# A differential-attention encoder layer on one core: the second map's weights are scaled on ScalarE instead of VectorE

### What does this kernel compute?

```
s1 = q1 @ k1.T * scale + bias
s2 = q2 @ k2.T * scale + bias
a  = softmax(s1) - lam * softmax(s2)
o  = a @ v
```

### What does the change do?

A new step `W n` is put into ScalarE's list behind the exponential M n, and C n on VectorE loses its scaling instruction. VectorE still forms the factor and still makes the sum, and waits for ScalarE between the two. W 7 stands at the start of the next head's turn, where C 7 stands on VectorE, and after the fourth head ahead of the first gate product's step.

```diff
-ACT_TURN = steps("q0 O0 k0 T7 q1 AV1 k1 O1 v0 X0 M0 v1 T0 X1 M1 h0 T1 X2 M2 h1 T2 X3 M3 T3 X4 VT0 M4 c1 AV0 T4 X5 M5 "
-                 "T5 X6 M6 b1 T6 X7 M7")
+ACT_TURN = steps("W7 q0 O0 k0 T7 q1 AV1 k1 O1 v0 X0 M0 W0 v1 T0 X1 M1 W1 h0 T1 X2 M2 W2 h1 T2 X3 M3 W3 T3 X4 VT0 M4 W4 c1 "
+                 "AV0 T4 X5 M5 W5 T5 X6 M6 W6 b1 T6 X7 M7")
-FROM_LAST_HEAD = steps("C7 O0 N0 N1 N2 N3 E0 T7 AV1 O1 N4 N5 N6 N7 E1")
+FROM_LAST_HEAD = steps("C7 W7 O0 N0 N1 N2 N3 E0 T7 AV1 O1 N4 N5 N6 N7 E1")
...
+                    elif kind == "W":
+                        blk = i * QB + (n if n < 7 else -1)
+                        act.wait_ge(combine, blk * 3 + 2)
+                        nc.scalar.activation(e[1][:], e[1][:], ACT.Copy, scale=weight2).then_inc(combine, 1)
...
+            last_turn("W7")
...
                         vec.tensor_scalar(weight2, recip[:, 1:2], neg_lam, None, ALU.mult).then_inc(combine, 1)
-                        dve.wait_ge(combine, blk * 3 + 2)
-                        vec.tensor_scalar(e[1][:], e[1][:], weight2, None, ALU.mult).then_inc(combine, 1)
                         dve.wait_ge(combine, blk * 3 + 3)
```

### What did one profiled run look like?

The page is one execution under the profiler, slowest core; times in us unless marked ns, Lnnn a source line. Parts: engine busy times, 40 slices in busy tenths (PEclk is TensorE's granted clock), DMA queues, the critical chain, the costliest instruction groups (busy, mean ns, idle before and its releaser), DMA issues.

```text
span 1406.0 us, 17135 instructions
## 1 busy us (share of the span) xinstructions
PE 1373.2 (98%) x6209; PEld 1114.7 (79%) x6209; DVE 993.9 (71%) x1415; ACT 599.2 (43%) x929; POOL 111.5 (8%) x73
## 2 busy tenths in 40 slices
PE   7999999999999999999999989999999999999998
PEld 6778778777777778788788868888888878888876
DVE  7786886886899754577374898676664677775566
ACT  6544544544544444501243443333333444454453
POOL 0000000000000000000000223333333000000000
PEclk9999999999999999999999999999999999999999
DMA  5111101101111333355621245444445955336333
GB/s 184 45 31 31 37 24 30 45 16 44 30 38 60 105 113 112 113 160 167 241 93 43 92 133 194 146 147 157 149 151 204 383 162 163 98 115 213 95 109 135
DMA packets 141613, 162.02 MB, mean 115 GB/s; under 512 B 6829, under 2 KB 88938, under 8 KB 141418
## 3 DMA queue, kind: packets, MB, share of 16 engines
q1 hardware_dynamic: 135392, 148.14, 32.6%
q10 hardware_dynamic: 6154, 13.01, 2.4%
HBM read 114.98 MB, written 46.14 MB: 115 GB/s over the span
## 4 chain that ended last, share of the span: by engine, by line
PE 80%; DVE 10%; DMA 4%; issue 3%; ACT 2%; SPq 0%; DVEq 0%; ACTq 0%
PE psum L859 33%; PE psum L976 26%; PE psum L1127 14%; DMA f_raw<-f_scratch 3%; PE psum L897 2%; PE psum L942 2%; PE psum L946 1%; PE psum L1104 1%; DVE v L2154 1%; DVE op L2134 1%; DVE t_sum L1846 1%; ACT op L1528 1%; DMA w_raw<-in_w_in 1%; DVE op L2137 1%; DVE g_sum L1846 0%
## 5 line engine op out<-in xcount | busy, mean ns | idle before, releaser
L1127 PE MATMUL psum<-op 128*128 128x512 f32 x1344 | 307.8, 390 | 4.4 <-DVE op L2137 4.2
L1127 PEld LDWEIGHTS psum<-op 128*128 128x128 f32 x1344 | 251.4, 188 | 60.7 <-issue 5.4
L859 PE MATMUL psum<-act_hi,w_hi 128*128 128x512 f32 x448 | 181.9, 406 | 1.5 <-DVE act_lo L1667 1.5
L859 PE MATMUL psum<-act_hi,w_lo 128*128 128x512 f32 x448 | 175.2, 391 | 0.0
L859 PE MATMUL psum<-act_lo,w_hi 128*128 128x512 f32 x448 | 174.6, 390 | 0.0
L2134 DVE TENSOR_TENSOR op<-v,op 128x512 fp32r<-128x512 f32 x112 | 78.4, 700 | 71.9 <-ACT op L1528 71.8
L1528 ACT ACTIVATE op<-v 128x512 fp32r<-128x512 f32 x112 | 70.4, 628 | 118.6 <-DVE v L2154 70.7
L2137 DVE TENSOR_TENSOR op<-f_raw,op 128x512 fp32r<-128x512 f32 x112 | 77.8, 694 | 34.2 <-ACT op L1530 34.2
L859 PEld LDWEIGHTS psum<-act_hi,w_hi 128*128 128x128 f32 x448 | 84.2, 188 | 21.7 <-issue 3.1
L859 PEld LDWEIGHTS psum<-act_lo,w_hi 128*128 128x128 f32 x448 | 84.3, 188 | 17.9 <-issue 1.9
L859 PEld LDWEIGHTS psum<-act_hi,w_lo 128*128 128x128 f32 x448 | 84.1, 188 | 18.2
(11 more groups left out here) (266 smaller groups left out, 2806.8 us busy)
## 6 DMA issues: line engine op xcount, KB each, us to landing
f_raw<-f_scratch SPq DMA_DIRECT2D x112, 256.0 KB, 2.7
w_raw<-in_w_in SPq DMA_DIRECT2D x34, 512.0 KB, 4.6
w_raw<-in_w_ff SPq DMA_DIRECT2D x32, 512.0 KB, 4.9
f_scratch<-f_out SPq DMA_DIRECT2D x56, 256.0 KB, 2.4
gates_scratch<-staging ACTq DMA_DIRECT2D x32, 256.0 KB, 2.0
gate_in<-gates_scratch SPq DMA_DIRECT2D x16, 512.0 KB, 4.2
v<-in_w_ff SPq DMA_DIRECT2D x8, 1024.0 KB, 8.1
v<-in_w_ff SPq DMA_DIRECT2D x4, 2048.0 KB, 10.2
```

What stands on the lines that cost most here:

```text
L859: mm = nc.tensor.matmul(bank, stat(a, kt), moving(b, kt), start=(n == 0), stop=(n == len(terms) - 1))
L1127: mm = nc.tensor.matmul(psum[:, (X_BANK, Z_BANK)[m % 2][t]], op[n % SLOTS][:, 2 + a, token_cols(t)], op[n % SLOTS][:, b], start=(m in (0, ...
```

### How fast was the old version?

| | |
|---|---|
| median of 3 runs | 1408.97 us (1408.23 to 1409.51) |
| the profiled execution | 1407.77 us, of it 1406.0 us between first and last instruction (the span) |
| TensorE busy | 1373.2 us, 98% of the span |
| VectorE busy | 993.9 us, 71% |
| ScalarE busy | 599.2 us, 43% |
| granted TensorE clock, mean | 0.997 |
| attention (heads 0 to 3) | from about 40 to about 432 us of the span |

### What was expected?

TensorE was taken to bound the attention, paying only delay beyond its cover: 3.78 us in heads 1 to 3, 0.62 in head 0, 0.39 behind head 3, together 4.79; 1408.97 + 4.8 = 1413.8 us, range 1412.3 to 1417.4.

### What happened to the run time?

About level: a run takes 0.23% more time than it did.

The changed kernel took 1412.35 us in the median (1411.03 to 1414.85, 7 runs) against 1409.02 (1407.68 to 1410.55, 7 runs) of the kernel before: a ratio of 1.0023, 95% interval 1.0013 to 1.0034. It is slower, by 3.3 us and 4.4 us. The forecast was 4.8 more.

What follows compares the result with a forecast made beforehand.

Steps and rivals of the forecast that it cites:

- A block's delay: Scaling on ScalarE takes 1.138 us in place of 0.754, so each block's join comes 0.39 us later.
- T 0: TensorE's step reading block 0's join, heads 1 to 3: delay 0.39 less cover 0.08, so 0.31 us each.
- T 3: TensorE's step reading block 3's join, heads 1 to 3: no cover, so 0.39 us each.
- T 4: TensorE's step at block 4, heads 1 to 3: waits for the bank freed by L1809, 0.39 us later each.
- T 5: TensorE's step reading block 5's join, heads 1 to 3: delay 0.39 against cover 0.22, so 0.17 us each.
- Head 0: First head: 0.16 us more cover at each of four places, so 0.62 us in place of 1.26.
- W 7 between heads: Block 7's scaling ahead of ScalarE's copies: T 7's low part ends 0.84 us later, costing nothing, 0.05 left beside the handover.
- Behind head 3: After the last head: C 7 comes later and AV 1 already waits for T 7's low part, so 0.39 us.
- Later stages only start later: Behind the attention: no added cost, as waits there hang on TensorE's position or on transfers asked for behind it.
- A: Rival: only places where the profile names a wait pay, 4 x 0.39 = 1.56 us, so 1410.5; chance 0.20.
- B: Rival: no cover, every block pays, 32 x 0.39 = 12.5 us, so 1421.5; chance 0.11, whole or part.
- C: Rival: ScalarE scales in under 0.75 us, the chain shortens, 3.0 us gained at most, so 1406.0; chance 0.05.

Runs made afterwards that it cites:

- the two halves: Scaling moved to ScalarE for blocks 1, 2, 6, 7 alone, and for blocks 0, 3, 4, 5 alone; ratios 1.0008 and 1.0030 to the kernel before.
- factor_ahead: Changed kernel, with VectorE forming the factor earlier, right behind M n, so ScalarE scales without waiting; ratio 0.9994 to the kernel before.
- tail_before: Kernel before, with the three sums between C 7 and T 7's low part behind head 3 spread out; ratio 0.9999 to the kernel before.
- the pair with the rearranged sums: Kernel before and changed kernel, both with three sums behind head 3 spread out; ratios 0.9999 and 1.0023 to the kernel before.
- the two comparisons: Changed kernel measured twice against the kernel before, the second time on the same chip; ratios 1.0023 and 1.0033.
- covered_only: Kernel before, with the scaling moved to ScalarE for blocks 1, 2, 6 and 7 alone; ratio 1.0008 to the kernel before.
- scaled_twice: Changed kernel, with ScalarE following each scaling by a plain copy of the tile onto itself; ratio 1.0240 to the kernel before.
- factor_ahead_order: As factor_ahead, with VectorE's output scaling E 1 and inner product c 1 moved ahead of joins 0 and 4; ratio 0.9996 to the kernel before.
- tail_after: Changed kernel with the three sums behind head 3 spread out as in tail_before; ratio 1.0023 to the kernel before.
- tail_ahead: factor_ahead with the three sums behind head 3 spread out as in tail_before; 1407.35 us against 1408.55, ratio 0.9991.

### Why the prediction came out as it did

- *What bounds, and the cover.* Right. The joins of blocks 0, 3 and 5 and the bank behind block 4 pay, those of 1, 2, 6 don't, and the two halves run apart show it. In heads 1 to 3 a lead of 0.13 to 0.14 is the least there is, in every kernel; in head 0 it is 0.05 to 0.06, below.
- *A block's delay.* Forecast 0.39, measured 0.40 (from the reciprocal's start to the join's start 1.24 us before, 1.64 after; at block 0 of heads 1 to 3, where rows 4 stand, 1.18 and 1.58). The single row of a like copy in rows 3, 1.138, stood for 1.153. Both handovers, taken at 0.04, are 0.04 and 0.03. By the price that the Trainium skill's page "ScalarE: Activation LUTs" gives (What ACT_TABLE_LOAD costs) the estimate was 1.132; the trace's 1.153 is 0.02 above it. The rule of that page of the Trainium skill (Rules for kernel authors) that multiplies belong on VectorE agrees with the change's outcome, 4.25 us more, but factor_ahead shows the same multiply on ScalarE with the attention 0.87 us shorter than before, once it isn't in the way.
- *T 0.* Forecast 0.31 in heads 1 to 3, measured 0.31 to 0.33. Right.
- *T 3.* Forecast 0.39 in each. Measured 0.39 in heads 2 and 3, but 0.19 in head 1: mis-sized there. In head 1 the profile of before has the stray 0.24 us between factor and scaling, shown above, that no other block has (from the reciprocal's start to the join's 1.45 in place of 1.24), and I read its end as a normal one.
- *T 4.* Forecast 0.39, measured 0.41, 0.42 and 0.39.
- *T 5.* Forecast 0.17, measured 0.06 to 0.09: mis-sized. I had X 5 start on the heels of L1809, so that all the cover was the lead of the join. In rows 6 X 5 starts at 194.91 although L1809 would have allowed it about 0.1 earlier; it had been waiting for its scores, whose last matmul ends at 194.85. After the change L1809 starts at 195.33 and X 5 at 195.94, 0.61 behind in place of 0.72, with the scores' last matmul ending at 195.59. That 0.1 was cover that I didn't see.
- *Head 0.* Forecast 0.62, measured 0.41: mis-sized. The forecast took 0.16 more cover at all four places, read at T 0 alone, and 0.14 as the handover there too. T 0 was to pay 0.15 and pays 0.08: the least lead in this head is 0.06, so its cover was 0.32 and not 0.24. T 3 pays 0.20 and T 4 0.23, where 0.23 each was forecast. T 5, T 1 and T 2 come 0.03 earlier each, no more than profiles differ by.
- *W 7 between heads.* Right that it costs nothing (the answer to rows 11): the low part of T 7 ends at 231.22 and AV 1 starts at 231.41 on its own time, though with only 0.05 us to spare over a handover of 0.14. The reciprocals start at 223.18, 0.75 later beside TensorE, where I had 0.84.

```profile
229.99 1.23 DVE L1672 TENSOR_TENSOR at_lo<-psum,at_hi 128x1024 fp32r<-128x1024 f32 x1
231.41 0.40 PE L859 MATMUL psum<-at_hi,v_hi 128*128 128x512 f32 x1
```

- *Behind head 3.* Forecast 0.39, measured 0.45. For block 7 of head 3 alone the time from the reciprocal's start to the join's is 1.69 and not 1.64.
- *Later stages only start later.* In the two profiles of the changed kernel this is so to within what executions differ by, 655.9 and 657.4 us against 655.8. But what I gave as the reason was too general: tail_before shows that a gain at AV 1 is taken back in the gate products. I take it that a delay passes through since VectorE's own queue carries it as well. The distances at the gate products' stall fit that: the change makes them 4.27 longer (431.66 to 435.93), and in the pair with the rearranged sums 4.23 (431.33 to 435.56), although AV 1 there is only 3.78 later. No run keeps VectorE in place while TensorE alone is late. And I had no term for the clock, which in one of two profiles took 1.6 us behind AV 1's longer stall.
- *The rivals.* A and B each fall by a run of their own. C's point of decision was right: the chain gets shorter, and the kernel not slower, once the stretch between exponential and join does, by whatever means; and the gain is 0.9 to 1.6 us of attention, under the 3.0 that I put as its most. In the whole none of these kernels is measurably faster than the kernel before.
- *The number.* In the attention the forecast was 4.79 and 4.25 was measured: the shares of T 3 in head 1, of T 5 and of head 0 were set 0.70 too high together, the others 0.16 too low. The whole grew by 3.3 and 4.4; by the intervals the first can be 1.8 to 4.8, the second 2.8 to 6.3. The last stage, 0.9 shorter in the first profile and 0.2 in the second, was not in the forecast, and as it doesn't follow the change in the other profiles I take that for chance.

What stays open is the difference between 3.3 and 4.4 us in the two comparisons; the intervals overlap, and a fall of the clock behind AV 1 that comes in some executions of the changed kernel would make such a difference, but only one profile of each kernel and comparison was read.

### What carries over to other kernels?

Moving an instruction from a busy engine to an idle one gains nothing when it stays in the same chain: the loaded engine's queue stands and waits for it, and its saved busy time comes back as idle time. Before such a move, set the end of each handed tile beside the start of its reader, take the smallest lead seen as the handover, call the rest cover, and compare it with the new instruction's length less the old one's. If the instruction needs a small operand first, form that operand early enough that the idle engine can go on without a handover in each direction: here this alone turned 4.25 us of loss in the attention into 0.87 of gain, which in the whole cannot be told from the kernel before. And ask what comes behind: a stall taken away in front of one stage can come back in the next, as in tail_before, where 1.69 us won at AV 1 were 0.33 some 50 us later.

### What did the runs show of the hardware?

Handovers between VectorE and ScalarE took 0.03 to 0.04 us, and from VectorE to a transpose on TensorE 0.13 to 0.14 in heads 1 to 3 and 0.05 to 0.06 in head 0. The same 1024 columns scaled by a column of factors took 0.754 us on VectorE and 1.153 on ScalarE.

I had not expected the short falls of the granted clock. Behind AV 1's stall TensorE was at 1.2 GHz for 3.4 us in the second profile of the changed kernel (stall 1.96 us), and likewise fell in covered_only (2.0) and scaled_twice (3.0), but not in the first profile of the changed kernel (2.00), nor in any kernel whose stall there was 1.54 or less. Stretches of covered_only, columns as in rows 1:

```profile
430.00:434.00 4.00, 2.03 (x10) 1.36 (x9) 3.96 (x5) 0.69 (x1) 0.00 (x0) 1.00 0.17 66
434.00:438.00 4.00, 4.00 (x12) 3.13 (x11) 3.96 (x3) 0.00 (x0) 0.00 (x0) 0.57 0.02 4
...
480.00:484.00 4.00, 2.27 (x6) 1.85 (x7) 3.96 (x6) 1.63 (x3) 0.00 (x0) 0.77 0.17 66
```

The last line is the second place, behind the stall of about 2 us in the gate products that every kernel here has. There the clock fell in six of 13 profiles (covered_only, scaled_twice, factor_ahead, factor_ahead_order, tail_after and tail_ahead), and not in the seven others, the two of the changed kernel and the one of before among them. Every profile also has a stall of 2.0 us near 675 in the kernel before's time, and there the clock fell in tail_before alone. So a stall of one length is followed by a fall in one profile and not in another.

What a fall costs depends on who sets the pace behind it. Behind AV 1 a fall of 3.4 us made the way to the next stall 1.6 us longer, in both profiles that have one; near 675 it also cost 1.6 (161.8 us to the next long stall in place of 160.1 to 160.3). In the gate products it cost less. From the end of that stall to a wait of 0.78 us some 100 us later, at 579.90 in the kernel before, it is 100.3 to 100.5 us in the seven profiles without a fall there, 100.7 to 100.8 in four of the six with one, 101.1 in scaled_twice and 100.3 in tail_after. Between the two, near 500, the seven have another stall of 0.8 to 1.2 us, which five of the six do not have: the fall took up time in which TensorE would have idled. The falls are a part of the 1 to 3 us and more by which single executions of a kernel differ: in tail_after the eight runs with a mean granted clock of 0.996 or 0.997 took 1410.9 to 1412.3 us, the two with 0.994 and 0.995 took 1415.0 and 1415.4.
